# Transformer layer with a 32-expert MoE, fp32: the expert loop splits all 24 weight pieces of a block, and GpSimd computes every third residual

## The edit

- Chunks are four k-tiles by 1024 columns each, for gate and up as well as for down, so a piece is one k-tile by 1024 columns. Gate and up become two halves of eight pieces, each adding into two PSUM banks.
- All 24 pieces of a block are split; the whole fp32 product and its semaphores are gone. There are six pairs of piece buffers.
- The residual of every third piece is computed on GpSimd; SyncE and TensorE wait on its own semaphore for these.
- The bias product runs over 128 rows, with the upper 64 zeroed once, and twice two matmuls a block. SwiGLU works on 512 columns, twice a block, and eight transposes of h come in two groups of four.
- The gather of a block is issued one block earlier, and the turned tokens are split at the end of the block before.

```diff
-    NB, PW, PC = 5, 1024, 4096 // 1024
...
+    NB, PW, PC = 6, 1024, 4
...
+        bgu_parts = R2r[:, 4096:6144]
...
-        GUC = 4
-        NPB = (SLOTS - 1) * PC
+        GUH = 2
+        NPB = SLOTS * PC
+        GUP = 2 * GUH * PC
...
         def expert_chunk(e, c):
-            if c < GUC:
-                return w_gu_v[:, bass.ds(e, 1), :, c * 512:(c + 1) * 512].rearrange("q e k n -> q (e k) n")
-            c -= GUC
+            if c < 2 * GUH:
+                return w_gu_v[:, bass.ds(e, 1), c % 2 * 4:(c % 2 + 1) * 4, c // 2 * 1024:(c // 2 + 1) * 1024]\
+                    .rearrange("q e k n -> q (e k) n")
+            c -= 2 * GUH
...
+        def raw_piece(p):
+            return ring[:, p // PC, p % PC * PW:(p % PC + 1) * PW]
+        def by_pool(p):
+            return p % 3 == 2
+        def split_before(p):
+            return sum(not by_pool(q) for q in range(p)), sum(by_pool(q) for q in range(p))
+        ND, NP = split_before(NPB)
+        def lo_wait(eng, b, p):
+            d, g = split_before(p + 1)
+            if by_pool(p):
+                eng.wait_ge(pool_lo_ready, b * NP + (NP + g))
+            else:
+                eng.wait_ge(lo_ready, b * ND + (ND + d))
...
-                    if c < SLOTS - 1:
-                        sp.wait_ge(lo_ready, first * NPB + (c + 1) * PC)
-                    else:
-                        sp.wait_ge(down_done, first + 1)
+                    d, g = split_before((c + 1) * PC)
+                    sp.wait_ge(lo_ready, first * ND + d)
+                    nc.sync.sem_inc(passed["sp"], 1)
+                    sp.wait_ge(pool_lo_ready, first * NP + g)
                     sp.dma_start(chunk_slot(c), expert_chunk(e, c)).then_inc(ring_in[c], 16)
...
+            nc.gpsimd.memset(bgu_parts[2 * E:P, :].bitcast(F32), 0.0).then_inc(zeros_ready, 1)
+            pool.wait_ge(zeros_ready, 1)
+            nc.gpsimd.tensor_copy(sel_c[:, :], sel_tab[:, 0:1].to_broadcast([P, P])).then_inc(sel_ready, 1)
...
+                def lo(p):
+                    pool.wait_ge(hi_ready, b * NPB + (p + 1))
+                    nc.gpsimd.tensor_tensor(w_lo[p % NB], raw_piece(p), w_hi[p % NB].bitcast(F32), ALU.subtract)\
+                        .then_inc(pool_lo_ready, 1)
+                lo(2)
+                columns(b)
+                lo(5)
+                lo(8)
+                scatter_before(b)
+                lo(11)
+                lo(14)
+                lo(17)
+                pool.wait_ge(gu_done, b * GUH + GUH)
+                nc.gpsimd.tensor_copy(sel_c[:, :], sel_tab[:, bass.ds(b + 1, 1)].to_broadcast([P, P]))\
+                    .then_inc(sel_ready, 1)
+                lo(20)
+                lo(23)
+                pool.wait_ge(gathered, (b + 2) * 16)
+                pool.wait_ge(x_turned, b + 2)
+                nc.gpsimd.tensor_copy(from_c[:, :], from_tab[:, bass.ds(b + 2, 1)]).then_inc(from_ready, 1)
+                pool.wait_ge(from_ready, b + 2)
...
-                act.wait_ge(down_done, b + 1)
+                act.wait_ge(piece_used, b * NPB + NB)
...
+                    def hi(*pieces_of):
+                        for p in pieces_of:
+                            c = p // PC
+                            if p % PC == 0:
+                                act.wait_ge(ring_in[c], (e + (uses[c] + 1)) * 16)
+                            act.wait_ge(piece_used, b * NPB + (p + 1))
+                            nc.scalar.activation(w_hi[p % NB], raw_piece(p), ACT.Copy).then_inc(hi_ready, 1)
+                    def sig(ch):
+                        act.wait_ge(gate_ready, b * GUH + ch + 1)
+                        nc.scalar.activation(sig_b, gate_b, ACT.Sigmoid, scale=ALPHA).then_inc(sig_ready, 1)
+                    def h_out(ch):
+                        act.wait_ge(h_turned, b * GUH + (ch + 1 + GUH))
+                        nc.scalar.activation(h_hi[:, 4 * ch:4 * ch + 4, :],
+                                             ps[:, 4 + ch, :].rearrange("p (k n) -> p k n", k=4),
+                                             ACT.Copy).then_inc(h_hi_ready, 1)
                     nc.scalar.activation(gs[:, 1:2], epsc[:, 0:1], ACT.Sigmoid)
...
+                    hi(0, 1, 2, 3, 4, 5)
                     results_out(b)
...
+                    hi(6, 7, 8, 9, 10, 11, 12, 13)
+                    sig(0)
+                    hi(14, 15, 16, 17)
+                    h_out(0)
+                    hi(18, 19, 20, 21)
+                    sig(1)
+                    hi(22, 23)
+                    h_out(1)
+                    x_hi_out(b + 1)
...
+                def swiglu(ch):
+                    dve.wait_ge(gu_done, b * GUH + (ch + 1))
+                    g2 = ps[:, 2 * ch:2 * ch + 2, :].rearrange("p a n -> p (a n)").rearrange("p (n g) -> p g n", g=2)
+                    nc.vector.tensor_scalar(gate_b, g2[:, 0, :], LIMIT, None, ALU.min).then_inc(gate_ready, 1)
+                    nc.vector.tensor_scalar(lin_b, g2[:, 1, :], LIMIT, -LIMIT, ALU.min, ALU.max)\
                         .then_inc(gu_read, 1)
...
+                    dve.wait_ge(gate_ready, b * GUH + (ch + 1))
+                    dve.wait_ge(gu_read, b * GUH + (ch + 1 + GUH))
+                    nc.vector.scalar_tensor_tensor(lin_b, lin_b, 1.0, gate_b, ALU.add, ALU.mult)\
+                        .then_inc(lg_ready, 1)
+                    dve.wait_ge(lg_ready, b * GUH + (ch + 1))
+                    dve.wait_ge(sig_ready, b * GUH + (ch + 1))
+                    dve.wait_ge(h_turned, b * GUH + (ch + 2))
+                    nc.vector.tensor_tensor(h_tok, lin_b, sig_b, ALU.mult).then_inc(h_ready, 1)
+                lo(0, 1, 3, 4, 6, 7, 9, 10, 12, 13)
+                swiglu(0)
+                lo(15, 16)
+                h_lo_out(0)
+                lo(18, 19)
+                swiglu(1)
+                lo(21, 22)
                 h_lo_out(1)
...
+                x_lo_out(b + 1)
...
-            def down_whole(b):
-                pe.wait_ge(down_in, b + 1)
-                pe.wait_ge(hT_ready, b * 2 + 2)
-                for i in range(FT // 2):
-                    for k in range(2):
-                        last = mm(ps[:, 6 + k, :], hT[:, i, :],
-                                  chunk_slot(SLOTS - 1)[:, i, k * BANK:(k + 1) * BANK], False, i == FT // 2 - 1)
-                last.then_inc(down_done, 1)
             with pe.Fori(0, total) as b:
...
-                down_whole(b)
-                for c in range(GUC):
-                    o = ps[:, c % 2, :]
-                    for p in range(PC * c, PC * (c + 1)):
-                        pe.wait_ge(lo_ready, b * NPB + (p + 1 + NPB))
-                        if p == 0:
+                def gate_up(ch, ks):
+                    for k in ks:
+                        p = ch * KD + k
+                        lo_wait(pe, b, p)
+                        if k == 0:
                             pe.wait_ge(x_split, b + 1)
-                        if p % PC == 0:
-                            pe.wait_ge(gu_read, b * GUC + (c + 1))
-                        for j in range(KP):
-                            k = p % PC * KP + j
-                            js = slice(j * 512, (j + 1) * 512)
+                            pe.wait_ge(gu_read, b * GUH + (ch + 1))
+                        for j in range(2):
+                            o, js = ps[:, 2 * ch + j, :], slice(j * 512, (j + 1) * 512)
                             mm(o, x_hi3[:, k, :], w_hi[p % NB][:, js], k == 0, False)
                             mm(o, x_lo3[:, k, :], w_hi[p % NB][:, js], False, False)
                             last = mm(o, x_hi3[:, k, :], w_lo[p % NB][:, js], False, False)
                         last.then_inc(piece_used, 1)
-                    if c == 0:
-                        pe.wait_ge(sel_ready, b + 1)
-                    mm(o, sel_c[:, :], bgu_parts[:, c * 512:(c + 1) * 512], False, True).then_inc(gu_done, 1)
-                    if c >= 1:
-                        turn_h(c - 1)
...
-            down_whole(total)
+                    if ks[-1] == KD - 1:
+                        if ch == 0:
+                            pe.wait_ge(sel_ready, b + 1)
+                        for j in range(2):
+                            last = mm(ps[:, 2 * ch + j, :], sel_c[:, :],
+                                      bgu_parts[:, (2 * ch + j) * 512:(2 * ch + j + 1) * 512], False, True)
+                        last.then_inc(gu_done, 1)
+                def down(ks):
+                    for i in ks:
+                        p = GUP + i
+                        lo_wait(pe, b, p)
+                        if i % 4 == 0:
+                            pe.wait_ge(h_split, b * GUH + (i // 4 + 1 + GUH))
+                        if i == 0:
+                            pe.wait_ge(y_ready, b * 2 + 2)
+                        for k in range(2):
+                            js = slice(k * BANK, (k + 1) * BANK)
+                            o = ps[:, 6 + k, :]
```

(178 more changed lines are left out.)

71 lines of the change are left out of this document (16 added, 55 removed).

## The computation

```python
def moe(u, w_router, b_router, w_gu, b_gu, w_down, b_down):   # 32 experts, top 4 of 32, blocks of 128 rows
    ...
    def expert_block(args):
        e, rows = args
        xb = xt[rows]                                   # 128 x 1024
        gu = xb @ w_gu[e] + b_gu[e]                     # 1024 -> 2048
        gate = jnp.minimum(gu[:, ::2], SWIGLU_LIMIT)
        lin = jnp.clip(gu[:, 1::2], -SWIGLU_LIMIT, SWIGLU_LIMIT)
        glu = gate * jax.nn.sigmoid(gate * SWIGLU_ALPHA)
        return ((lin + 1.0) * glu) @ w_down[e] + b_down[e]   # 1024 -> 1024

    y = lax.map(expert_block, (block_expert, row_tok.reshape(n_blocks, MOE_BLOCK)))
    y = y.reshape(R, D) * row_gate[:, None]
    out = jnp.zeros((N, D), xt.dtype).at[row_tok].add(y)
```

## Baseline

| | |
|---|---|
| time, median of 3 | 1955.38 us |
| span of the profiled execution | 1956.4 us |
| PE busy | 1818.6 us, 93% |
| DVE busy | 1379.5 us, 71% |
| ACT busy | 1149.0 us, 59% |
| POOL busy | 290.2 us, 15% |
| PE matmuls in the chain that ended last | 82% of the span (line 1321) |
| split copy of ACT (L872), 128x1024 | 1058 ns each |
| residual of DVE (L1228), 128x1024 | 1219 ns each |
| SP issues of one expert's first and the next one's first chunk | at 1022.73 and 1061.05 us |

### Its profile

How to read it: one execution, slowest core, us unless ns; L and a number is a source line. 1 busy time by engine, 2 the same in 40 slices (tenths; PEclk the granted TensorE clock), 3 DMA queues, 4 the chain that set the end, 5 groups by cost and what they waited for, 6 DMA issues and landing times.

```text
span 1956.4 us, 24381 instructions
## 1 busy us (share of the span) xinstructions
PE 1818.6 (93%) x7296; PEld 1299.2 (66%) x7296; DVE 1379.5 (71%) x1805; ACT 1149.0 (59%) x1532; POOL 290.2 (15%) x321
## 2 busy tenths in 40 slices
PE   6982789997799999999999999999999999999977
PEld 5861468843577777677767767776777777677746
DVE  2599752213687887788788878877887888788743
ACT  3442532211477776777677677767776776777652
POOL 2682124400100100010110001010001100010000
PEclk9995889998899999999999999999999999999989
DMA  7220002264589999995899679489999999999811
GB/s 276 98 86 0 1 0 86 86 229 161 174 315 364 343 354 364 351 330 169 319 351 349 228 247 331 151 318 348 352 362 366 344 354 361 358 341 363 303 54 43
DMA packets 198944, 490.59 MB, mean 251 GB/s; under 512 B 6660, under 2 KB 7300, under 8 KB 198854
## 3 DMA queue, kind: packets, MB, share of 16 engines
q1 hardware_dynamic: 186630, 445.02, 62.3%
q0 software_dynamic: 11712, 43.00, 8.3%
q10 hardware_dynamic: 576, 2.23, 0.4%
HBM read 464.02 MB, written 26.21 MB: 251 GB/s over the span
## 4 chain that ended last, share of the span: by engine, by line
PE 87%; DVE 5%; issue 5%; ACT 2%; DMA 1%; DVEq 0%; POOL 0%; SPq 0%; POOLq 0%; ACTq 0%
PE ps L1321 82%; PE ps L1592 2%; PE ps L1553 2%; DVE R L1011 1%; DVE mx L1028 0%; PE ps L1330 0%; DMA X<-in_x 0%; ACT ringr L917 0%; DVE nrl L1037 0%; DMA R<-u_rows,from_c 0%; DVE X L975 0%; DVEq L1007 0%; DVE ps L1024 0%; DVE X L1066 0%; DVE R L1038 0%
## 5 line engine op out<-in xcount | busy, mean ns | idle before, releaser
L1228 DVE TENSOR_TENSOR UTr<-ring,R2r 128x1024 fp32r<-128x1024 f32 x560 | 675.7, 1219 | 197.1 <-ACT R2r L872 187.9
L1321 PE MATMUL ps<-R2r,R4r 128*128 128x512 f32 x2030 | 670.0, 403 | 0.0
L872 ACT ACTIVATE R2r<-ring 128x1024 fp32r<-128x1024 f32 x560 | 582.1, 1058 | 111.2 <-PE ps L1321 109.4
L1321 PE MATMUL ps<-UTr,R4r 128*128 128x512 f32 x1120 | 437.0, 390 | 0.0
L1321 PEld LDWEIGHTS ps<-R2r,R4r 128*128 128x128 f32 x2030 | 376.2, 188 | 86.3 <-issue 16.7
L1321 PE MATMUL ps<-ring,R 128*128 128x512 f32 x704 | 310.2, 595 | 2.3 <-DVE R L1090 2.3
L1321 PEld LDWEIGHTS ps<-UTr,R4r 128*128 128x128 f32 x1120 | 210.2, 188 | 45.3
L1321 PEld LDWEIGHTS ps<-ring,R 128*128 128x128 f32 x704 | 133.8, 190 | 156.9 <-issue 151.4
L1321 PE MATMUL ps<-R1r,R4r 128*128 128x512 f32 x770 | 213.1, 395 | 0.0
L1228 DVE TENSOR_TENSOR R1r<-ring,R1r 128x1024 fp32r<-128x1024 f32 x140 | 170.7, 1219 | 0.0
L1321 PEld LDWEIGHTS ps<-R1r,R4r 128*128 128x128 f32 x770 | 141.8, 188 | 36.9 <-issue 8.6
(11 more groups left out here) (236 smaller groups left out, 1767.5 us busy)
## 6 DMA issues: line engine op xcount, KB each, us to landing
ring<-in_w_gate_up SPq DMA_DIRECT2D x128, 2048.0 KB, 14.7
ring<-in_w_down SPq DMA_DIRECT2D x64, 2048.0 KB, 10.0
ring<-in_w_in SPq DMA_DIRECT2D x9, 2048.0 KB, 9.5
ring<-in_w_o SPq DMA_DIRECT2D x2, 2048.0 KB, 8.5
ring<-in_w_ple_gate SPq DMA_DIRECT2D x2, 2048.0 KB, 15.9
X<-in_x SPq DMA_DIRECT2D x4, 512.0 KB, 6.7
ring<-in_w_attn_out SPq DMA_DIRECT2D x1, 2048.0 KB, 7.6
ring<-in_w_conv_out SPq DMA_DIRECT2D x1, 2048.0 KB, 7.7
```

The source lines that it names most:

```text
L872: nc.scalar.activation(w_hi[p % NB], ring[:, c, p % PC * PW:(p % PC + 1) * PW], ACT.Copy)\
L1228: nc.vector.tensor_tensor(w_lo[p % NB], ring[:, c, p % PC * PW:(p % PC + 1) * PW], w_hi[p % NB].bitcast(F32), ALU.subtract).then_inc(lo_re ...
L1321: return nc.tensor.matmul(o, a, b, start=start, stop=stop, **kw)
```

## Timing with the edit

Slower: a run takes 10.8% more time than it did.

The changed kernel takes 2166.7 us (median of 4 runs, 2165.61 to 2168.93) against 1954.63 us for the kernel before (median of 4, one run more than above): a ratio of 1.108, with a 95% interval of 1.1065 to 1.1096. It is slower by 212 us, 6.06 us for each of the 35 blocks. The profiled execution has a span of 2164.8 us.

A forecast was written before the change was run, and what follows sets the result against it. TensorE was taken to bound the expert loop at 38.33 us a block; 2.5 us saved less 0.3 us for DMA, 2.2 us net over 35 blocks, 77 us, plus 3 us outside gave 1955 - 80 = 1875 us, range 1850 to 1902 us.

The forecast's parts named there:

- TensorE sets the pace and loses 2.5 us of work a block (35.8 us): Expert loop: TensorE, busy all 38.33 us of a block, sheds fp32 product, bias gaps and transpose time, 2.5 us together.
- the 3 us counted on top: Outside the loop: product behind the last block goes, start waits longer for GpSimd; 3 us saved for both.
- The gaps around the bias product: TensorE's bias matmuls: with 128 rows in place of 64 the gaps go, four times 0.3 us, 1.2 us a block.
- 0.3 us a block given back to DMA: Expert loop's weight loads: DMA share already 1.00 at 357 GB/s, bytes stay; 0.3 us a block of the saving deducted.
- GpSimd's subtractions "fit": Expert loop: GpSimd's eight subtractions, about 2.18 us each, fit in a block, the third piece with little room.
- VectorE's 28 us: VectorE's work in a block of the expert loop, forecast to fall from 30.85 us to about 28 us.
- GpSimd's 17.4 us: GpSimd's eight subtractions in a block of the expert loop, about 2.18 us each, 17.4 us in all.
- The other side: Strongest way to a slower kernel: the loop takes some 39.3 us a block, 1990 us in all; chance of slower 0.05.
- They slow each other on their shared traffic: Expert loop, first way to slower: GpSimd and VectorE slow each other; some 39.3 us a block; chance of slower 0.05.
- Late residuals: Expert loop, second way to slower: GpSimd's late residuals stall TensorE over 2.5 us every block; chance of slower 0.05.

## Afterwards

### Why the prediction was wrong

The main cause of the measured outcome: GpSimd's eight subtractions of 128x1024 a block and VectorE's operations with two inputs in SBUF didn't run at the same time; they took turns. With GpSimd's subtractions taken out the changed kernel took 1854.85 us, with them 2166.7 us: 312 us, or 8.9 us a block. It isn't GpSimd's time as such, since fills of 2.5 us in their place left 1852.62 us; and eight such subtractions a block, whose results nobody reads, added to the kernel before, cost 275 us there.

- **TensorE sets the pace and loses 2.5 us of work a block (35.8 us).** As to TensorE's work this was right, and shown once GpSimd's subtractions were left out: 35.47 us a block, TensorE busy for all of the stretch from 700 to 1700 us. 35 blocks times 38.33 - 35.47 = 2.86 us make 100 us, and that kernel took 101 us less than the kernel before; the 3 us counted on top, for the product behind the last block and the start, were about 1 us there. The gaps around the bias product went as argued. This is TensorE after the change, the last matmul of the half, the two of the bias, the next:

```profile
1019.91 0.39 PE L1357 MATMUL ps<-UTr,R4r 128*128 128x512 f32 x1
...
1020.13 0.63 PE L1357 MATMUL ps<-R2r,sel_c 128*128 128x512 f32 x2
...
1020.60 0.62 PE L1357 MATMUL ps<-R2r,R4r 128*128 128x512 f32 x2
```

  From 1019.91 to 1020.60 three matmuls take 0.69 us, 0.23 us each; before, the two steps into and out of one bias product of 64 rows took 0.75 us, 0.3 us more than two such steps. The Trainium skill's page TensorEngine Tiling (Array Packing), section Key Properties, says that a change of the tiling mode drains TensorE; the gaps at 64 rows, and their absence at 128, agree.

- **0.3 us a block given back to DMA.** Not needed: at 35.47 us a block, in the kernel without GpSimd's subtractions, TensorE never waited, with the DMA share at 0.93 and 347 GB/s.

- **GpSimd's subtractions "fit": this step failed.** VectorE's 28 us and GpSimd's 17.4 us were laid side by side, each against the 35.8 us of TensorE. Sixteen residuals of 1.22 us and eight of GpSimd's 2.40 us take turns, 38.7 us a block, above TensorE's 35.8 us before anything else of VectorE is counted. Four operations of SwiGLU a block, each 0.69 us with both inputs in SBUF, make it 41.5 us. VectorE's busy time in a block was 40.9 us, with its residuals recorded at 1.9 to 2.6 us on average. That made SwiGLU late. ScalarE waited up to 5.1 us for it, TensorE 1.9 us on average twice a block, and the clock then fell to its lower level for some matmuls. A block took 44.4 us on average (38.33 + 6.06): 5.6 us of TensorE idle and 38.9 us of TensorE busy, at a granted clock of 0.95. How much of the 2.9 us between 41.5 and 44.4 is the clock's wasn't tried apart. GpSimd's price was also misread: 2178 ns was a mean over two shapes; the 128x1024 one takes 2.40 us alone. And VectorE's own 28 us has no working behind it: four residuals of 1.22 us fewer than the 30.85 us before give 26.0 us, and with GpSimd's subtractions left out it measured 26.9 us.

- **The other side.** "They slow each other on their shared traffic" was named as the strongest way to a slower kernel, but at 39.3 us a block, 3.5 us above the forecast of TensorE's work, and with 5% for any slower outcome. The first of the two was the mechanism that came, as taking turns and not as a mere slowing; it cost 8.9 us a block. Late residuals as such stalled nothing: the fills of 2.5 us show it.

The trace of before could have told it. In its timeline, ahead of the expert loop, the same operation of VectorE (L1090, eight executions, median 2.57 us, shortest 0.69) stands beside a subtraction of GpSimd and, behind GpSimd's last one at 387.5 us, alone:

```profile
298.02 0.69 DVE L1088 TENSOR_TENSOR R<-R,ps 128x512 f32<-128x512 f32 x1 [12.30 <-PE ps L1321]
298.75 0.69 DVE L1089 TENSOR_TENSOR R<-R,ps 128x512 f32<-128x512 f32 x1
299.09 2.39 POOL L557 TENSOR_TENSOR ringr<-ring,ringr 128x1024 fp32r<-128x1024 f32 x1 [2.08 <-ACT ringr L678]
299.47 2.57 DVE L1090 TENSOR_TENSOR R<-R 128x512 f32<-128x512 f32 x1
...
397.38 0.69 DVE L1090 TENSOR_TENSOR R<-R 128x512 f32<-128x512 f32 x1
```

L1090 has two inputs in SBUF and lasts 2.57 us beside GpSimd, 0.69 us without; it ends at 302.04, and GpSimd ended at 301.48. L1089, whose second input is in PSUM, overlaps GpSimd's start and holds neither side: it keeps its 0.69 us and GpSimd its 2.39. The Trainium skill's page SBUF — State Buffer, section Who interferes with whom, says that a VectorE instruction with two SBUF inputs contends with a GpSimd instruction that reads SBUF, and that contention between the two engines is an exclusive lock. The traces agree: 2.57 us against 0.69 here, 1.9 to 2.6 us against 1.22 for the residuals of the changed kernel, 1.65 to 1.70 us against 1.22 where subtractions were added to the kernel before.

### What to carry to other kernels

Before work is moved from VectorE to GpSimd, add up VectorE's operations with two inputs in SBUF and GpSimd's operations that read SBUF as if one engine ran them (here 41.5 us, 38.7 of it the subtractions, against a bound of 35.8 us; the block took 44.4 us): an operation that costs 1.22 us on VectorE took 2.40 us of that common time on GpSimd, so moving it made VectorE's load heavier. With all 24 residuals of a block on VectorE and none on GpSimd the same change took 1908.09 us, 2.4% less than the kernel before. GpSimd's fills ran beside VectorE at no cost, and VectorE's operation with one input in PSUM ran on. Look in the trace of before for one operation at two lengths: the long ones name the neighbour that held them.

### What else the runs showed of the hardware

- The holding goes both ways and hits tiny operations too. Behind its subtraction GpSimd's copy of 128x1 took 1.18 us in the changed kernel and 0.18 us with the subtractions left out.

```profile
L672 POOL COPY from_c<-from_tab 128x1 int32 x29 | 34.2, 1180 | 0.0
```

```profile
L674 POOL COPY from_c<-from_tab 128x1 int32 x28 | 5.1, 183 | 145.5 <-PE ps L1591 145.5
```

  The first row is the kernel after, the second the one without GpSimd's subtractions. The ends say what the microsecond is. The changed kernel's 128x1 copies from 700 to 1700 us that took over 1 us each ended 0.03 to 0.06 us behind the end of a VectorE instruction; one ran from 1046.07 to 1047.25, and VectorE's residual ended at 1047.20.
- The waiting is recorded as busy time of the engine that waits. VectorE's busy time rose by 342.5 us with fewer residuals to compute; the ends of the instructions show that it is waiting.
- With GpSimd's subtractions left out the loop's weights landed at 347 GB/s, against 318 GB/s from 700 to 1700 us before. That is mostly the shorter block with the same bytes. But the DMA share rose only from 0.90 to 0.93, so a share of 1.00 would move 373 GB/s in place of 353, an estimate from these figures (347/0.93 and 318/0.90). The gate and up loads have rows of 4 KB in place of 2 KB; whether that is the reason wasn't tried apart.
